# A hybrid decoder step on 8 cores: GpSimd takes the latents' and the recurrence output's mean squares to the power -1/2, evictions go by bank, DMA requests are spaced and three pieces of work are reordered

### What is the reference?

```
def mixer_layer(x, pos, mem_k, mem_v, s0, attend, lb, g_norm, w_in, g_q, w_uq, g_kv, g_ho, w_branch, w_out):
    h = rmsnorm(x, g_norm)
    z = jnp.einsum('btd,de->bte', h, w_in)
    (cq, ckv_raw, kr, z_a, f_raw, qb_raw, i_raw, z_b, qc_raw, z_c, g_raw) = jnp.split(
        z, np.cumsum(SPLITS)[:-1], axis=-1)
    q = jnp.einsum('btr,rhe->bthe', rmsnorm(cq, g_q), w_uq)
    ckv = rmsnorm(ckv_raw, g_kv)                       # the latents, 256 wide
    o_a = attend(q_nope, q_pe, ckv, k_pe)              # causal, or over 4096 paged past tokens
    f = lb + (1.0 - lb) * jax.nn.sigmoid(f_raw)
    o_b, s_new = hgrn2_recurrence(silu(qb_raw), 1.0 - f, log(f), i_raw, s0)
    o_b = rmsnorm(o_b, g_ho)                           # per head, 64 wide
    o_c = cross_attn(qc_raw, mem_k, mem_v)             # 256 memory tokens
    o = jnp.stack([o_a * silu(z_a), o_b * silu(z_b), o_c * silu(z_c)], axis=2)
    proj = jnp.einsum('btne,ned->btnd', o, w_branch)
    y = jnp.einsum('btd,de->bte', jnp.sum(sigmoid(g_raw) * proj, axis=2), w_out)
    return x + y, ...
```

### Which lines change?

- Block one: a block's three banks are evicted by three VectorE instructions in place of one; `project` runs the high part bank by bank and waits for each bank's eviction only. The last head's turned keys, and the turned states, are copied by ScalarE earlier in its order; TensorE's last state products follow the first latent query.
- Block two: ScalarE writes mean squares plus epsilon (Identity) in place of their roots, for the latents and the recurrence output. GpSimd raises them to -0.5 with a tensor_tensor against a broadcast column of -0.5, and multiplies the second by the branch gate. VectorE's seven reciprocals on these tiles go, and so does one product. The transposes of the own keys start one level earlier, in two signalled halves. ScalarE's group comes ahead of two roots.
- Block four: branch-weight load i waits for row maximum i // 2 + 2; gather n waits for the exponentials of head n + 1 in place of n.

The diff without the declarations, the calls of latent_scale and the count in one wait of the rotary key:

```diff
@@ -466,7 +466,7 @@
                 for h in range(HB):
-                    act.wait_ge(s_be, KVC + h + 1)
+                    act.wait_ge(s_be, 3 * (KVC + h + 1))
                     nc.scalar.activation(sig[h % 2], sig[h % 2], ACT.Sigmoid).then_inc(s_sg, 1)
@@ -475,13 +475,13 @@
                 nc.scalar.copy(hParts[:, :, 0:OWN], hOwn).then_inc(s_hph, 1)
+                turned(HB - 1)
                 own_high(act, 0)
                 own_high(act, 1)
-                turned(HB - 1)
+                act.wait_ge(s_st, HB // 2)
+                nc.scalar.copy(flat(turnedStates), bank(5))
                 own_high(act, 2)
                 own_high(act, 3)
-                act.wait_ge(s_st, HB // 2)
-                nc.scalar.copy(flat(turnedStates), bank(5))
 
@@ -530,10 +530,14 @@
 
+                def kept(dst, first):
+                    for s in range(3):
+                        at = slice(SPAN * s, SPAN * s + SPAN)
+                        nc.vector.tensor_tensor(dst[:, at], bank(first + s, n=SPAN), rstd[:, at], ALU.mult).then_inc(s_be, 1)
                 for b in range(B_LAT, B_F):
                     dve.wait_ge(s_bp, b - B_LAT + 1)
-                    nc.vector.tensor_tensor(spans_of(ckvT[:, b - B_LAT, :]), three(3 * (b - B_LAT)), spans_of(rstd), ALU.mult)\
-                        .then_inc(s_be, 1)
+                    kept(ckvT[:, b - B_LAT, :], 3 * (b - B_LAT))
                 dve.wait_ge(s_ve, PT + 2)
@@ -541,7 +545,7 @@
                         dve.wait_ge(s_kt, h - 1)
-                    nc.vector.tensor_tensor(spans_of(f), three(0 if h else 3), spans_of(rstd), ALU.mult).then_inc(s_be, 1)
+                    kept(f, 0 if h else 3)
                     dve.wait_ge(s_sg, h + 1)
...
@@ -635,19 +639,26 @@
 
-                def project(b, first):
+                def project(b, first, kept=0):
                     pe.wait_ge(s_bl, b - B_LAT + 1)
                     pe.wait_ge(s_wc, b + 1)
                     high, low, coarse = (w[b % SPLIT] for w in (wHigh, wLow, wCoarse))
-                    parts = ((high, hHigh, 128), (coarse, hLow, 128), (low, hCoarse, 128))
+                    parts = ((coarse, hLow, 128), (low, hCoarse, 128))
                     if b == B_KR:
-                        parts = ((high, hHigh, 128), (coarse, hLow, 64))
+                        parts = ((coarse, hLow, 64),)
+                    for s in range(3):
+                        if kept:
+                            pe.wait_ge(s_be, 3 * (kept - 1) + s + 1)
+                        for c in range(DC):
+                            nc.tensor.matmul(bank(first + s, n=SPAN), high[:, c, :], hHigh[c][:, SPAN * s:SPAN * s + SPAN],
+                                             start=c == 0, stop=False, skip_group_check=b == B_KR)
                     for part, (w, x, n) in enumerate(parts):
                         for c in range(DC):
                             for s in range(3):
                                 mm = nc.tensor.matmul(bank(first + s, n, n=SPAN), w[:, c, 0:n], x[c][:, SPAN * s:SPAN * s + SPAN],
-                                                      start=part == 0 and c == 0,
-                                                      stop=part == len(parts) - 1 and c == DC - 1, skip_group_check=b == B_KR)
+                                                      start=False, stop=part == len(parts) - 1 and c == DC - 1,
+                                                      skip_group_check=b == B_KR)
                     mm.then_inc(s_bp, 1)
@@ -681,20 +692,19 @@
                 for h in range(HB):
-                    pe.wait_ge(s_be, KVC if h < 2 else KVC + h)
-                    project(B_F + h, 0 if h else 3)
+                    project(B_F + h, 0 if h else 3, KVC + h if h != 1 else 1)
                     if h >= 3 and h % 2:
                         states(h // 2 - 1)
                     if h >= 1:
                         turn(h - 1)
 
-                pe.wait_ge(s_be, KVC + HB)
-                project(B_KR, 0)
+                project(B_KR, 0, KVC + HB)
                 turn(HB - 1)
                 pe.wait_ge(s_hown, DC)
-                for n in range(LEAD):
-                    latent_query(n)
+                latent_query(0)
                 states(HB // 2 - 1)
+                latent_query(1)
+                latent_query(2)
 
...
@@ -968,15 +981,16 @@
                         memory_high(c)
+                    group(g)
                     if g == MEMORY_GROUPS[0] - 1:
                         root(2, rstdM, bank(3, at=M, n=M), D)
                         root(1, rstdQ, bank(3, n=OWN), QL)
-                    group(g)
                 high(7)
                 for c in range(KVC):
                     nc.scalar.activation(squaresKv[:, c, :], ckvT[:, c, :], ACT.Square).then_inc(s_sqk, 1)
                 high(8)
-                root(3, spans_of(rstdKv), three(0), KVL)
+                act.wait_ge(s_sum2, 3)
+                nc.scalar.activation(spans_of(rstdKv), three(0), ACT.Identity, scale=1.0 / KVL, bias=epsilon).then_inc(s_root2, 1)
                 act.wait_ge(s_sqk, KVC)
@@ -992,8 +1006,9 @@
                     group(g)
+                act.wait_ge(s_tk, 1)
+                nc.scalar.copy(flat(kN), ps[:, 0:1024]).then_inc(s_tke, 1)
                 act.wait_ge(s_tk, 2)
-                nc.scalar.copy(flat(kN), ps[:, 0:1024]).then_inc(s_tke, 1)
                 nc.scalar.copy(flat(kNew[0:NEW]), ps[0:NEW, 1024:2048]).then_inc(s_tke, 1)
@@ -1003,7 +1018,7 @@
                 act.wait_ge(s_sumo, 1)
-                nc.scalar.activation(pairs_of(rstdO), out_view(2), ACT.Sqrt, scale=1.0 / VB, bias=epsilon).then_inc(s_rooto, 1)
+                nc.scalar.activation(pairs_of(rstdO), out_view(2), ACT.Identity, scale=1.0 / VB, bias=epsilon).then_inc(s_rooto, 1)
                 high(TAIL + 4)
@@ -1015,6 +1030,7 @@
             def _(pool):
+                nc.gpsimd.memset(minusHalf, -0.5).then_inc(s_half, 1)
                 for g in range(1, len(GROUPS)):
@@ -1025,10 +1041,19 @@
 
+                        pool.wait_ge(s_root2, 3)
+                        pool.wait_ge(s_half, 1)
+                        nc.gpsimd.tensor_tensor(rstdKv, rstdKv, minusHalf.to_broadcast([128, T]), ALU.pow).then_inc(s_ki, 1)
                         pool.wait_ge(s_kg, KVC)
-                        pool.wait_ge(s_ki, 3)
+                        pool.wait_ge(s_ki, 1)
                         for c in range(KVC):
                             nc.gpsimd.tensor_tensor(ckvT[:, c, :], ckvT[:, c, :], rstdKv, ALU.mult).then_inc(s_kn, 1)
+                    if g == LAST_GROUP:
+                        pool.wait_ge(s_rooto, 1)
+                        pool.wait_ge(s_gp, len(SILU))
+                        nc.gpsimd.tensor_tensor(flat(rstdO), flat(rstdO), minusHalf.to_broadcast([128, 4 * OWN]), ALU.pow).then_inc(s_ki, 1)
+                        pool.wait_ge(s_ki, 2)
+                        nc.gpsimd.tensor_tensor(flat(rstdO), flat(branchGate[:, 4:8, :]), flat(rstdO), ALU.mult).then_inc(s_rg, 1)
                     if g in SILU:
@@ -1064,9 +1089,6 @@
 
-                def latent_scale(s):
-                    at = slice(SPAN * s, SPAN * s + SPAN)
-                    nc.vector.reciprocal(rstdKv[:, at], rstdKv[:, at]).then_inc(s_ki, 1)
                 for g in range(1, MEMORY_GROUPS[0]):
...
@@ -1153,15 +1171,13 @@
 
-                dve.wait_ge(s_rooto, 1)
-                for x in range(4):
-                    chain.link(nc.vector.reciprocal(rstdO[:, x, :], rstdO[:, x, :]))
-                    summed(TAIL + 4 + x)
-                    low(TAIL + 4 + x)
-                chain.link(nc.vector.scalar_tensor_tensor(pairs_of(oRec), out_view(0), vec[:, V_HO:V_HO + 1], pairs_of(rstdO),
-                                                          ALU.mult, ALU.mult))
-                dve.wait_ge(s_gp, len(SILU))
-                chain.link(nc.vector.tensor_tensor(flat(oT[:, 4:8, :]), flat(oRec), flat(branchGate[:, 4:8, :]), ALU.mult))
+                for g in range(TAIL + 4, LAST_GROUP - 1):
+                    summed(g)
+                    low(g)
+                dve.wait_ge(s_rg, 1)
+                nc.vector.scalar_tensor_tensor(pairs_of(oT[:, 4:8, :]), out_view(0), vec[:, V_HO:V_HO + 1], pairs_of(rstdO), ALU.mult,
+                                               ALU.mult)
+                summed(LAST_GROUP - 1)
 
@@ -1277,11 +1293,14 @@
                 pe.wait_ge(s_up, 22)
+                pe.wait_ge(s_kl, 7)
+                for h in range(HB):
+                    mm = nc.tensor.transpose(bank(h // 4, at=128 * (h % 4), n=128), kOwn[:, h, NEW:OWN], ident)
+                mm.then_inc(s_tk, 1)
                 pe.wait_ge(s_kl, 8)
                 for h in range(HB):
-                    nc.tensor.transpose(bank(h // 4, at=128 * (h % 4), n=128), kOwn[:, h, NEW:OWN], ident)
                     mm = nc.tensor.transpose(bank(2 + h // 4, NEW, 128 * (h % 4), 128), kOwn[:, h, 0:NEW], ident)
-                mm.then_inc(s_tk, 2)
```

(16 more changed lines are left out.)

### What does the profiler show before the change?

The page is one execution under the profiler, slowest core; times in us unless marked ns, Lnnn a source line. Parts: engine busy times, 40 slices in busy tenths (PEclk is TensorE's granted clock), DMA queues, the critical chain, the costliest instruction groups (busy, mean ns, idle before and its releaser), DMA issues. The chain is left out here.

```text
span 518.4 us, 8585 instructions; the slowest of 8 cores (502.9 to 518.4 us)
## 1 busy us (share of the span) xinstructions
PE 476.9 (92%) x3623; PEld 388.9 (75%) x3623; DVE 296.8 (57%) x391; ACT 206.9 (40%) x315; POOL 93.0 (18%) x64
## 2 busy tenths in 40 slices
PE   3998998999999999899999989998999399999995
PEld 1555576877777778898999988897976268657894
DVE  3897131076534347288898776598727453432463
ACT  4891462142111114558532245485435332320352
POOL 0372062133000001021051111002004330000120
PEclk9998999999999999889999998998999799999999
DMA  8912024111410002947565667485408731900701
GB/s 207 321 68 102 1 82 122 42 40 42 163 69 13 1 1 86 276 167 245 183 233 167 216 207 232 161 249 160 139 1 246 272 110 30 349 12 0 287 2 44
DMA packets 23800, 69.32 MB, mean 134 GB/s; under 512 B 3185, under 2 KB 5521, under 8 KB 23633
## 3 DMA queue, kind: packets, MB, share of 16 engines
q1 hardware_dynamic: 22066, 63.53, 37.9%
q0 software_dynamic: 1408, 4.72, 2.5%
q10 hardware_dynamic: 288, 0.52, 0.3%
HBM read 65.42 MB, written 2.29 MB: 131 GB/s over the span
## 5 line engine op out<-in xcount | busy, mean ns | idle before, releaser
L648 PE MATMUL ps<-h_low_and_coarse,weights_low_and_coarse 128*128 128x344 bf16 (+1 forms) x504 | 75.4, 309 | 0.0
L648 PEld LDWEIGHTS ps<-h_low_and_coarse,weights_low_and_coarse 128*128 128x128 bf16 (+1 forms) x504 | 48.7, 98 | 24.3 <-issue 0.2
L281 ACT CAST own_weights_high<-sb 128x1024 fp32r<-128x1024 f32 x44 | 44.9, 1044 | 35.3 <-DMA sb<-w_own 23.1
L288 DVE TENSOR_TENSOR own_weights_low<-sb,own_weights_high 128x1024 bf16<-128x1024 f32 x44 | 55.1, 1288 | 3.5 <-ACT own_weights_high L281 3.4
L1186 PE MATMUL ps<-own_h_parts,own_weights_high 128*128 128x272 f32 x288 | 47.1, 308 | 2.6 <-PEq L366 2.6
L648 PE MATMUL ps<-h_high,weights_high 128*128 128x344 f32 x264 | 44.6, 324 | 3.6 <-DVE sb L544 2.2
L648 PEld LDWEIGHTS ps<-h_high,weights_high 128*128 128x128 f32 x264 | 41.6, 188 | 5.1 <-DVE sb L544 3.2
L1186 PEld LDWEIGHTS ps<-own_h_parts,own_weights_high 128*128 128x128 f32 x288 | 40.0, 199 | 3.3 <-issue 2.8
L470 ACT ACTIVATE sb<-sb 128x1032 f32<-128x1032 f32 x8 | 8.5, 1067 | 79.7 <-DVE sb L544 79.7
L579 POOL TENSOR_TENSOR weights_low_and_coarse<-raw_weights,weights_high 128x1024 bf16<-128x1024 f32 x10 | 28.1, 2820 | 58.1 <-ACT weights_high L412 58.0
L589 PE MATMUL ps<-weights_low_and_coarse,h_low_and_coarse 128*128 128x512 bf16 x144 | 36.1, 403 | 2.4 <-ACT weights_low_and_coarse L431 1.1
(11 more groups left out here) (330 smaller groups left out, 889.1 us busy)
## 6 DMA issues: line engine op xcount, KB each, us to landing
sb<-w_own SPq DMA_DIRECT2D x45, 512.0 KB, 5.3
raw_weights<-w_all SPq DMA_DIRECT2D x14, 512.0 KB, 4.0
sb<-w_branch SPq DMA_DIRECT2D x24, 256.0 KB, 6.2
sb<-w_mem SPq DMA_DIRECT2D x8, 512.0 KB, 5.3
sb<-w_out SPq DMA_DIRECT2D x8, 512.0 KB, 7.1
tokens<-x_t SPq DMA_DIRECT2D x7, 516.0 KB, 12.7
raw_weights<-w_own SPq DMA_DIRECT2D x6, 512.0 KB, 5.7
sb<-w_uq SPq DMA_DIRECT2D x3, 512.0 KB, 5.3
```

The costliest lines, as they stand in the source:

```text
L281: nc.scalar.copy(ownHigh[n % PARTS], block_at(k)).then_inc(s_ohi, 1)
L288: nc.vector.tensor_tensor(ownLow[n % PARTS], block_at(k), ownHigh[n % PARTS].bitcast(F32), ALU.subtract)\
L648: mm = nc.tensor.matmul(bank(first + s, n, n=SPAN), w[:, c, 0:n], x[c][:, SPAN * s:SPAN * s + SPAN], start=part == 0 and c == 0, stop=part ...
```

### How fast was the old version?

| | before |
|---|---|
| time, median of 3 runs (range) | 517.29 us (516.96 to 521.32) |
| time of the profiled execution | 520.31 us |
| span of it on the slowest core, core 5 | 518.4 us |
| spans of cores 0 to 7 | 508.7, 503.5, 502.9, 510.7, 510.4, 518.4, 505.6, 513.4 us |
| TensorE (PE) busy, core 5 | 476.9 us, 92% |
| VectorE (DVE) busy | 296.8 us, 57% |
| ScalarE (ACT) busy | 206.9 us, 40% |
| GpSimd (POOL) busy | 93.0 us, 18% |
| mean granted TensorE clock, core 5 | 0.973 of 2.4 GHz |
| HBM read, written | 65.42 MB, 2.29 MB |

### What happened to the run time?

Slower: a run takes 37.7% more time than it did.

| | before | after |
|---|---|---|
| time, median of 4 runs (range) | 519.31 us (516.96 to 521.83) | 711.12 us (708.79 to 717.87) |
| ratio to before, 95% interval | | 1.377 (1.362 to 1.393) |
| time and span of the profiled execution | 520.31, 518.4 us | 708.79, 707.0 us |
| TensorE busy / idle, slowest core | 476.9 / 41.5 us | 484.1 / 222.9 us |
| GpSimd busy | 93.0 us | 343.3 us |

The time rose by 191.8 us. On every core the span after lies between 699.8 and 707.0 us; against the spans of before each core lost 181 to 204 us. The ratio counts undisturbed executions alone (before: 516.96 and 517.29 us), so it is not 711.12 / 519.31, and the medians of the experiments leave out two executions, of 553.67 and 552.38 us, in which the cores of one die ran at a granted clock near 0.86.

A forecast was written before the change was run, and what follows sets the result against it. The prediction took TensorE, busy 92% of the slowest core's span, as the bound. It summed 518.4 - 8 - 2.5 = 508, plus 1.9 us for the launch, to about 509.5, and predicted 509 us, range 503 to 517.

The forecast's parts named there:

- The power's price: GpSimd's powers in block two: the reciprocals leave VectorE, which TensorE hardly waits for there; near 0 us expected.
- strongest way to the other side: GpSimd's last power, 544 columns: above about 24 ns a column the stage's end would wait; slower by over 1%: 0.12.
- the example at thirty times: Last power at thirty times the subtraction's column cost: 38 us, some 26 us late, kernel about 535 us.
- The stop in attention: TensorE's 8.3 us wait on core 5, read as instructions late behind DMA transfers; spacing loads and gathers gives about -8 us.
- Evictions by bank and earlier transposes: TensorE's waits of 2.2 us (L544) and 2.4 us (L1134) partly removed: together -2 to -3 us on every core.
- The reciprocals that leave VectorE: Reciprocals taken off VectorE, which TensorE hardly waits for there: near 0 us.

### Why was the prediction wrong?

The main cause of the 191.8 us is that raising to a power on GpSimd takes 0.16 us a column: 164.7 us for the latents' 1032 columns and 87.9 us for the recurrence output's 544. With a product in place of each power, on the same tiles with the same waits, they took 1.9 and 1.8 us and the kernel 506.34 us; with ScalarE's roots and VectorE's reciprocals put back it took 511.81 us; with the power 711.12. So without the powers the kernel comes out within the 503 to 517 us that were forecast, and the miss is the powers' alone.

- *The power's price (the step that failed).* The prediction put the powers off the path at no cost, and named as its strongest way to the other side that a column would cost over ten times a subtraction, 24 ns. It gave a kernel slower by over 1% a chance of 12%. A column costs 68 times as much as one of the subtraction, 160 ns. The nearest row, a subtraction of 1032 columns in 2.42 us, was taken as the measure of a different operation, and there was no row for the power at all: the range should have been open on that side. Even the example at thirty times, 535 us, was too small. (Two of its sums are slightly off: 508 and 1.9 make 509.9 us, not 509.5, and 38 us against the 13.5 us until the consumer is due is 25 us late, not 26. Neither bears on the outcome.)
- *Where the powers would tell.* The prediction looked at the second power only, whose consumer was due 13.5 us after its start; that reasoning was right in kind, and the second power costs 75.6 us (with it alone taken out the kernel fell from 711.12 to 635.49 us). The first power was not priced. Its result is needed only in the next block, but behind the power in GpSimd's own order stand the products of the gates, for whose buffers ScalarE waits and then TensorE. It costs 123.7 us (635.49 with it alone, 511.81 with neither). One VectorE product that began with this power lasted 82.5 us and made TensorE wait 75.0 us; but with the power cut in twelve pieces that hold was gone, TensorE waited 128.2 us for the gates in place of 75.0 + 44.2, and the kernel took 724.98 us. So the hold only placed part of the loss earlier.
- *The stop in attention, 8 us.* The size came out at about half. With only the branch weights' loads spaced and the gathers one head later, the long stop on core 5 went from 8.3 to 2.8 us in the profiled executions, but the time only from 518.67 to 514.52 us: 4.1 us, of ranges that overlap (516.61 to 520.65 and 512.56 to 517.20). Cores that had no long stop had spans of 510 to 511 us and set the time once it is short. The prediction also took core 5 for the one that pays, by one execution; in six others the slowest was core 4, 6 or 7. That instructions arrive late behind the transfers was not tested by itself; from 400 to 411 us, in the long stop, the DMA engines of core 5 were busy throughout at 376 GB/s, and the stop was shorter with the transfers spaced, which fits that reading and does not show it.
- *Evictions by bank and earlier transposes, 2 to 3 us.* TensorE's waits for the evictions fell from 2.2 to 0.7 us in the first block. The wait for the transposes differs by core (up to 2.4 us before, up to 0.6 with the whole change, up to 2.0 with the roots back and 2.8 with the product), so what the order alone gave there is not shown. With the roots back, all the rest of the change gave 6.9 us, about 4.1 of them by the requests; some 2.7 are left for these and the other orders. That agrees with the 2 to 3 that were forecast, but runs of one kernel differ by 4 to 5 us, and neither piece was run by itself.
- *The reciprocals that leave VectorE, near 0.* With the product in place of the power the kernel was 5.5 us faster than with the roots back. So the idea had a gain to collect if the operation had been cheap; that rests on one run.

### What carries over to other kernels?

Price an operation by a row of that operation on that engine, never by another operation of the same shape. Where it is suspected, run the kernel once with a cheap operation in its place: that changes one word, and here it separated 711 from 506 us. An instruction whose result is needed late is still on the path if its engine has short work behind it that others wait for, so look at what stands next in that engine's order. And when one core has a stop, the gain from removing it is bounded by the next slowest core, so read the spans of all cores, in several executions, first.

### What did the runs show of the hardware?

- GpSimd's power costs 0.160 us a column of 128 float32 elements, and 0.164 in pieces of 86 columns (169.1 us for twelve, or 14.1 each). Its subtraction costs 2.42 us for 1032 columns and its product with the broadcast column 1.9 us; VectorE's addition of two tiles of that size costs 1.22 us. The Trainium skill, GPSIMD Engine Reference, section 4.1 "Engine selection", puts elementwise additions, products and maxima of two inputs at about twice VectorE's time on GpSimd. The rows of plain arithmetic agree (2.42 against 1.22 us); the power, at 68 times the subtraction, cannot be priced like them.
- VectorE multiplies two tiles in SBUF (136 columns, 0.36 us) three times in a row; the one that ran into the start of the first power was on record for 82.5 us, half of the power's 164.7, and on every core one of the three had 81.9 to 82.5 us. In the second half of that power, in the whole of the second and beside the twelve pieces, VectorE's instructions with two SBUF inputs ran at their usual lengths (two subtractions of 1024 columns in 2.35 us). With a product in place of the power, GpSimd had three products of 1.9 to 2.4 us in a row, and VectorE's three took 2.0 to 2.6 us each beside them (core 1). The Trainium skill, SBUF — State Buffer, section "SBUF: two separate sides", says of such a VectorE instruction and one of GpSimd that whichever starts first has the shared ports for its whole length and the other is blocked. The three products of 2.0 to 2.6 us agree with it. The one long hold begins like it but ended at half, and 2.35 us for two subtractions in the midst of a power are no block. Here the measurement decides, and what ended the hold at half stays open.
- TensorE's granted clock stood near the lower of its two levels (0.52 to 0.53, where 0.5 is 1.2 GHz) through each of the three long waits, and eight matmuls of the same shape took 2.18 us right behind the first wait and 1.25 us later, in a stretch with a mean granted clock of 0.89.
